# The loop's 4 MB weight transfers issued by two queues in turn, with a shorter ring, earlier homes and a rewritten last group

### What does this kernel compute?

```python
h = rmsnorm(x, mix_norm[l])
z = h @ w_in[l]
y_pool = pool_mixer(z_pool, pool_w[l], pool_scale[l]) @ w_branch_pool[l]
y_attn = dsa_attention(q, k, v, qi, z_ki, z_wi, rel_bias) @ w_branch_attn[l]
merged = gates[:, :, 0] * y_pool + gates[:, :, 1] * y_attn
x = x + merged @ w_out[l]
h2 = rmsnorm(x, ffn_norm[l])
# moe(h2): combine is zero for the experts a token didn't choose
for e in range(N_EXPERTS):                       # 32 experts
    gu = hf @ w1[e] + b1[e]                      # w1[e] is 1024 x 2048 float32, 8 MB
    act = (g_ * sigmoid(SWIGLU_ALPHA * g_) * (u_ + 1.0))
    out = out + combine[:, e:e + 1] * (act @ w2[e] + b2[e])   # w2[e] is 1024 x 1024, 4 MB
return rmsnorm(x + out, final_norm)
```

### Which lines change?

Five things are done. The ring has three slots instead of seven, and the first two homes (each 2 MB) lie in room of their own, so that their transfers are issued during the mixer part, after ring loads 12 and 14, and the third ahead of ring load 24. In the loop, now five groups, the 4 MB transfers are issued in turn by SP and by GpSimd. The last group of four experts is written out with 2 MB transfers from SP; of the last expert's, the last of w1 and the last of w2 are cut in halves of 1 MB, and its w2 is laid out by halves of columns. The last expert's result goes through one float32 matmul per accumulator instead of three in the split form. The final norm is dealt out over ACT and DVE in another order. The code for tokens beyond 64 slots follows suit and isn't executed here unless an expert has more than 64 tokens.

```diff
-FRING = 7
+FRING = 3
...
-        first = [o_masks, o_bias + 3 * CHUNK, o_bias, o_gates, o_bias + CHUNK, o_bias + 2 * CHUNK,
-                 o_split, o_split + CHUNK, o_hT, o_xs]
+        first = [o_early, o_early + CHUNK, o_masks, o_gates, o_bias, o_bias + CHUNK, o_split, o_split + CHUNK, o_hT, o_xs]
...
# sync
+                    if use in (12, 14):
+                        c = (use - 12) // 2
+                        chunk(0, c, place[c], chunk_loaded[c])
...
+                    if use == 24:
+                        sp.wait_ge(hmax_ready, 2 * NH)
+                        sp.wait_ge(piece_used, P_BA)
+                        chunk(0, 2, place[2], chunk_loaded[2])
...
             former_use = (
-                ((hmax_ready, 2 * NH), (piece_used, P_BA)),
-                ((low_ready, 42),),
-                ((logit_read, NH), (low_ready, 44)),
                 ((merged, 4),),
-                ((low_ready, 48),),
+                ((logit_read, NH), (low_ready, 50)),
                 ((low_ready, 52),),
+                ((piece_used, N_PIECES - 2),),
                 ((piece_used, N_PIECES),),
                 ((piece_used, N_PIECES),),
-                ((parts_done, 1),),
                 ((gather_done, 1),),
             )
...
             def load_group(r, g):
-                for c in range(TURNS * QUADS):
+                for c in range(0, TURNS * QUADS, 2):
                     i = slots[c % QUADS]
                     sp.wait_ge(chunks_used, (r * NE + g * GROUP) * STEPS + 4 * (c - QUADS + 1))
                     sp.dma_start(quad[i], w12[g * GROUP + c // 3, c % 3, :, :]).then_inc(quad_loaded[i], 16)
 
-            with sp.Fori(FIRST, NE // GROUP) as g:
+            with sp.Fori(FIRST, GROUPS - 1) as g:
                 load_group(0, g)
+
+            for c in range(GROUP * CHUNKS):
+                e, j, i = NE - GROUP + c // CHUNKS, c % CHUNKS, halves[c % (2 * QUADS)][0]
+                former = 2 * (c - 2 * QUADS + 1) if c >= 2 * QUADS else 4 * (c // 2 - QUADS + 1)
+                sp.wait_ge(chunks_used, (NE - GROUP) * STEPS + former)
+                if e < NE - 1 or j < CHUNKS - 3:
+                    chunk(e, j, place[i], chunk_loaded[i])
+                elif j == CHUNKS - 2:
+                    sp.dma_start(place[i], w2_last[0, :, :]).then_inc(chunk_loaded[i], 16)
+                else:
+                    src, loaded = (w12[e, j // 2, :, CHUNK:], tail_loaded[0]) if j == CHUNKS - 3 else (w2_last[1, :, :], tail_loaded[1])
+                    sp.dma_start(place[i][:, 0:SLOT], src[:, 0:SLOT]).then_inc(chunk_loaded[i], 16)
+                    sp.dma_start(place[i][:, SLOT:CHUNK], src[:, SLOT:CHUNK]).then_inc(loaded, 16)
...
# gpsimd
+            def load_group(r, g):
+                for c in range(1, TURNS * QUADS, 2):
+                    i = slots[c % QUADS]
+                    pool.wait_ge(chunks_used, (r * NE + g * GROUP) * STEPS + 4 * (c - QUADS + 1))
+                    pool.dma_start(quad[i], w12[g * GROUP + c // 3, c % 3, :, :]).then_inc(quad_loaded[i], 16)
+
+            with pool.Fori(FIRST, GROUPS - 1) as g:
+                load_group(0, g)
...
# tensor
+            def last_expert():
...
+                scatter_even(u)
+                pe.wait_ge(act_ready, u + 1)
+                for c in range(4):
+                    ins = nc.tensor.transpose(GA[:, c * P:(c + 1) * P], act[:, c * P:(c + 1) * P], ident)
+                ins.then_inc(actT_done, 1)
+                pe.wait_ge(actT_ready, u + 1)
+                for c, bk in enumerate((UA, YT)):
+
+                    for k in range(0, KD, 2):
+                        if k % 4 == 0:
+                            w = loaded_step(0, GROUPS - 1, GROUP - 1, KD + 2 * c + k // 4).rearrange("p (k n) -> p k n", k=4)
+                        if c and k == KD // 2:
+                            pe.wait_ge(tail_loaded[1], 16)
+                        for part, kk in ((lo, k), (hi, k + 1)):
+                            a_k = actT[:, (kk % 4) * P + (kk // 4) * SLOTS:(kk % 4) * P + (kk // 4 + 1) * SLOTS]
+                            ins = mm(bk[part, :], a_k, w[:, kk % 4, :], start=k == 0, stop=k == KD - 2)
+                        if k % 4:
+                            ins.then_inc(chunks_used, 1)
+                pe.wait_ge(gT2_ready, 2)
+                for c in range(2):
+                    pe.wait_ge(y_low, 2 * u + c + 1)
+                    for b in range(TB):
+                        mm(YSUM[2 * b + c][:, :], gT2[:, b * P:(b + 1) * P], yl[c], start=False, stop=True,
+                           skip_group_check=True).then_inc(scattered, 1)
```

More of the change, by code:

```diff
@@ L191, in hybrid_block @@
         count = at("count", o3 + 2048 + 456, 1, i32, 1)
+        gT2 = at("gT2", o_masks + D, SEQ)
+        yl = [at(f"yl{c}", o_masks + D + SEQ + c * HALF, HALF) for c in range(2)]
+        junk = at("junk", o_xs, TB * D).rearrange("p (b d) -> p b d", b=TB)
         o_bias = top[0]
@@ L196, in hybrid_block @@
         ring = new("ring", FRING * SLOT).rearrange("p (r n) -> p r n", r=FRING)
+        o_early = top[0]
+        top[0] += 2 * CHUNK
         o_gates = top[0]
@@ L200, in hybrid_block @@
         o_split = top[0]
-        wh = new("wh", LOOK * PIECE, f32r).rearrange("p (i n) -> p i n", i=LOOK)
-        wl = new("wl", LOOK * PIECE, f32r).rearrange("p (i n) -> p i n", i=LOOK)
+        wh, wl = [], []
+        for i in range(0, LOOK, 2):
+            for tiles, name in ((wh, "wh"), (wl, "wl")):
+                tiles += [new(f"{name}{i + j}", PIECE, f32r) for j in range(2)]
         o_hT = top[0]
@@ L263, in hybrid_block @@
         b1_high, b1_split = sem("b1_high"), sem("b1_split")
+        tail_loaded = [sem(f"tail_loaded{i}") for i in range(2)]
+        gT2_done, gT2_ready, out_ready = sem("gT2_done"), sem("gT2_ready"), sem("out_ready")
+        scaled_ready = sem("scaled_ready")
         iota_ready = sem("iota_ready")
@@ L270, in hybrid_block @@
         END = FIRST * GROUP * CHUNKS
-        first = [o_masks, o_bias + 3 * CHUNK, o_bias, o_gates, o_bias + CHUNK, o_bias + 2 * CHUNK,
-                 o_split, o_split + CHUNK, o_hT, o_xs]
-        assert len(first) == PLACES and o_masks + SLOT == o3 and o_xs + SLOT == o1 and FRING == 7
+        first = [o_early, o_early + CHUNK, o_masks, o_gates, o_bias, o_bias + CHUNK, o_split, o_split + CHUNK, o_hT, o_xs]
+        assert len(first) == PLACES and o_masks + SLOT == o3 and o_xs + SLOT == o1 and o_early == o_bias + 2 * CHUNK
         place = [at(f"place{i}", off, CHUNK) for i, off in enumerate(first)]
         quad = [at(f"quad{i}", o_bias + 2 * i * CHUNK, 2 * CHUNK) for i in range(QUADS)]
-        order = [c % PLACES for c in range(4 * PLACES)] + [1, 5, 2, 4, 3, 6, 7, 8]
-        assert len(order) == END
+        order = [c % PLACES for c in range(END - 2 * QUADS)] + [0, 1, 4, 5, 3, 6, 7, 8]
         plan = []
@@ L283, in hybrid_block @@
             plan.append((i, len(uses) + 1, uses[-1] if uses else None))
[L284 to L287, removed]
+        halves = plan[END - 2 * QUADS:]
+        slots = [(first[halves[2 * n][0]] - o_bias) // (2 * CHUNK) for n in range(QUADS)]
+        assert sorted(slots) == list(range(QUADS))
+        for n, (i, _, _) in enumerate(halves):
+            assert first[i] == o_bias + (2 * slots[n // 2] + n % 2) * CHUNK
         gain_free = 2 * (1 + max(c for c, i in enumerate(order) if first[i] == o_masks))
@@ L366, in _ @@
                 with sp.Fori(1, ROUNDS) as r:
-                    with sp.Fori(0, NE // GROUP) as g:
+                    with sp.Fori(0, GROUPS) as g:
                         load_group(r, g)
-            for q in range(4):
-                b, half = q // 2, slice(q % 2 * HALF, (q % 2 + 1) * HALF)
-                sp.wait_ge(h_ready, 2 * TB + q + 1)
+            for b, c, ready, n in ((0, 1, out_ready, 1), (1, 1, h_ready, 2 * TB + 1),
+                                   (1, 0, out_ready, 2), (0, 0, h_ready, 2 * TB + 2)):
+                half = slice(c * HALF, (c + 1) * HALF)
+                sp.wait_ge(ready, n)
                 sp.dma_start(out[b * P:(b + 1) * P, half], hs[:, b, half]).then_inc(out_saved, 16)
@@ L423, in _ @@
             pool.dma_start(gfin, final_norm.partition_broadcast(P)).then_inc(gfin_loaded, 16)
+            def load_group(r, g):
[5 more added lines that the diff above has]
+                load_group(0, g)
+            pool.wait_ge(count_ready, 1)
+            most = pool.value_load(count[0:1, 0:1], min_val=0, max_val=SEQ)
+            with pool.If(most > SLOTS):
+                with pool.Fori(1, ROUNDS) as r:
+                    with pool.Fori(0, GROUPS) as g:
+                        load_group(r, g)
         @block.scalar
@@ L646, in _, with expert_group @@
-            experts_round(0)
+            def expert_group(r, g, final=False):
+                for i in range(GROUP):
+                    u = r * NE + g * GROUP + i
+                    a.wait_ge(gclip_ready, u + 1)
```

(181 more changed lines are left out.)

123 lines of the change are left out of this document (31 added, 92 removed).

### Where does the old version spend its time?

How to read it: one execution, slowest core, us unless ns; L and a number is a source line. 1 busy time by engine, 2 the same in 40 slices (tenths; PEclk the granted TensorE clock), 3 DMA queues, 4 the chain that set the end, 5 groups by cost and what they waited for, 6 DMA issues and landing times.

```text
span 1114.4 us, 12364 instructions
## 1 busy us (share of the span) xinstructions
PE 1021.7 (92%) x5014; PEld 507.5 (46%) x5014; DVE 301.1 (27%) x682; ACT 220.4 (20%) x377; POOL 18.2 (2%) x26
## 2 busy tenths in 40 slices
PE   5999999999999999898988888898989898989896
PEld 5987776434343434343434343434343343434343
DVE  4866576221212121212121211112121211111212
ACT  5555644111111111111111111011111110111112
POOL 1200020000000000000000000000000000000000
PEclk9999999999999999999999999999999999999998
DMA  9954379999999999999999999999999999999992
GB/s 346 349 190 151 114 285 392 427 427 426 428 426 418 426 437 431 430 428 431 433 433 432 431 431 432 432 429 433 431 432 429 433 433 433 433 429 432 431 432 103
DMA packets 31407, 437.23 MB, mean 392 GB/s; under 512 B 2905, under 2 KB 4113, under 8 KB 15761
## 3 DMA queue, kind: packets, MB, share of 16 engines
q1 hardware_dynamic: 29920, 431.53, 91.9%
q0 software_dynamic: 1168, 5.01, 1.1%
q10 hardware_dynamic: 288, 0.25, 0.1%
HBM read 435.73 MB, written 2.11 MB: 393 GB/s over the span
## 4 chain that ended last, share of the span: by engine, by line
PE 63%; DMA 32%; DVE 2%; issue 1%; ACT 1%; SPq 0%; DVEq 0%; ACTq 0%
DMA quad<-in_w 31%; PE bank L1291 26%; PE bank L1334 13%; PE bank L1016 6%; PE bank L1017 5%; PE bank L1018 5%; PE bank L1250 3%; PE bank L1207 1%; DMA ring<-in_w_in 1%; PE bank L1317 1%; PE bank L1300 0%; ACT r L616 0%; PE bank L1308 0%; PE bank L1006 0%; ACT r L637 0%
## 5 line engine op out<-in xcount | busy, mean ns | idle before, releaser
L1291 PE MATMUL bank<-quad,r 128*64 128x512 f32 x1536 | 348.3, 609 | 39.5 <-DMA quad<-in_w 39.5
L1291 PEld LDWEIGHTS bank<-quad,r 128*64 128x64 f32 x1536 | 116.0, 140 | 257.2 <-issue 240.8
L1334 PE MATMUL bank<-quad,r 128*64 128x512 f32 x768 | 170.1, 595 | 13.5 <-issue 8.8
L957 DVE TENSOR_SCALAR r<-bank 128x512 f32<-128x512 f32 x32 | 22.1, 692 | 415.5 <-PE bank L1291 415.5
L973 DVE TENSOR_TENSOR ysl<-bank,ysh 64x512 fp32r<-64x512 f32 x64 | 44.1, 688 | 300.8 <-ACT ysh L643 299.8
L630 ACT ACTIVATE r<-r 128x512 f32<-128x512 f32 x32 | 20.2, 631 | 480.2 <-DVE r L957 480.2
L1291 PE MATMUL bank<-place,r 128*64 128x512 f32 x512 | 111.8, 594 | 1.2 <-ACT r L616 1.2
L1334 PEld LDWEIGHTS bank<-quad,r 128*64 128x64 f32 x768 | 61.3, 137 | 108.6 <-issue 108.6
L643 ACT ACTIVATE ysh<-bank 64x512 fp32r<-64x512 f32 x64 | 37.9, 592 | 232.8 <-PE bank L1334 232.0
L680 DVE TENSOR_TENSOR wl<-ring,wh 128x1024 fp32r<-128x1024 f32 (+1 forms) x52 | 64.2, 1243 | 46.3 <-ACT wh L463 45.7
L1250 PEld LDWEIGHTS bank<-r,hs 128*128 128x128 f32 x544 | 63.3, 192 | 14.4 <-issue 13.7
(11 more groups left out here) (193 smaller groups left out, 783.5 us busy)
## 6 DMA issues: line engine op xcount, KB each, us to landing
quad<-in_w SPq DMA_DIRECT2D x72, 4096.0 KB, 29.9
place<-in_w SPq DMA_DIRECT2D x48, 2048.0 KB, 16.2
ring<-in_w_in SPq DMA_DIRECT2D x16, 1024.0 KB, 13.1
ring<-in_w_out SPq DMA_DIRECT2D x4, 1024.0 KB, 4.9
ring<-in_w_branch_pool SPq DMA_DIRECT2D x2, 1024.0 KB, 5.0
ring<-in_w_branch_attn SPq DMA_DIRECT2D x2, 1024.0 KB, 4.9
ring<-in_w_in SPq DMA_DIRECT2D x2, 768.0 KB, 10.4
xs<-in_x SPq DMA_DIRECT2D x2, 512.0 KB, 5.4
```

The source lines that it names most:

```text
L957: nc.vector.tensor_scalar(gclip, GA[:, :], LIMIT, None, ALU.min).then_inc(gclip_ready, 1)
L1291: ins = mm(bk[part, :], xgT[i // 2 % 2][:, k, own], w[:, c1:c1 + HALF], start=False, stop=k == KD - 1)
L1334: ins = mm(YT[part, :], a_k, w[:, kk, c1:c1 + HALF], start=k == 0, stop=k == KD - 1)
```

### What were the times without the change?

| | before |
|---|---|
| median of 3 runs | 1116.76 us (1115.7 to 1117.56) |
| the profiled execution, its own time | 1116.21 us |
| its span in the trace | 1114.4 us |
| PE busy | 1021.7 us, 92% |
| DVE / ACT / POOL busy | 301.1 / 220.4 / 18.2 us |
| moved by DMA | 437.23 MB, mean 392 GB/s |
| granted TensorE clock, mean | 0.988 |

### What happened to the run time?

About level: a run takes 0.46% less time than it did.

| | before | changed |
|---|---|---|
| median of 5 runs | 1116.84 us (1115.7 to 1117.56) | 1111.48 us (1110.78 to 1112.86) |
| ratio, 95% interval | | 0.9954 (0.994 to 0.9969) |
| the profiled execution, its own time | 1116.21 us | 1110.78 us |
| its span | 1114.4 us | 1109.1 us |
| PE busy | 1021.7 us | 1022.4 us |

The change makes the kernel 5.4 us faster, by 0.3 to 0.6%. The forecast was 20.3 us, and a range from 1089 to 1106 us.

A forecast was written before the change was run, and what follows sets the result against it. Transfers bound the kernel from about 150 us, so the last byte of the experts' weights plus the compute behind it sets the end. Saving 8 us at the start and 12 at the end: 1116.8 - 20 = 1096.5 us, between 1089 and 1106.

The forecast's parts named there:

- First term: At the start, three 2.1 MB transfers moved into idle DMA time end the weight stream near 1083 instead of 1091 us: 8 us.
- The ring of three: In the shortened ring, loads should still be ahead of PE, which needs 1 MB in about 6 us; perhaps 1 to 2 us of stalls.
- Second term: Behind the last byte, cut transfers and one float32 scatter matmul per accumulator leave 11 us of work instead of 23.4: saves 12 us.
- The two queues at nothing: In the loop, alternating queues was priced at nothing: engines are already busy at 1.00 and one more queue adds no engine.
- The way to a slower kernel: Transfers through GpSimd's queue run below 430 GB/s or start late; thirty, each 1 us longer, cost 30 us: 1126 us; slower: 0.06.

### Why was the prediction wrong?

The main cause of the measured outcome is the rewritten last group. Put alone into the kernel before, together with the reordered final norm, it gave 1111.34 us against 1116.88 us, 5.5 us, as much as the whole change (5.4 us). The early homes (a home is the buffer that a transfer fills) and the second queue, which were also changed, nearly cancel. The second queue alone, in the kernel before, cost 6.1 us (1122.99 us); beside the new last group it costs 1.0 to 1.6 us (1112.37 against 1111.34 us with the old homes, 1111.48 against 1109.87 us with the new), and the early homes with the shorter ring give 0.9 to 1.5 us back (1111.48 against 1112.37 us, 1109.87 against 1111.34 us). The spreads of these small pairs overlap, so their direction is likely and their size isn't settled; the two large effects stand clear of the spreads. The early homes alone, without the new last group, were not run.

Within the last group the traces give positions, and no run takes its pieces apart. Compared with the kernel before, the last w1 product of the changed kernel ends 3.3 us earlier, the scatter behind w2 is 3.1 us shorter, and norm and store are 1.2 us longer. The scatter's share follows from its duration, 3.6 instead of 6.7 us. For w1 the likely reason is the size of the transfers: before, PE stood until 1083.2 us for a transfer of 4 MB, half of the last w1 at once, and with 2 MB transfers the work on its first half can begin sooner. That is argued and not shown.

**What bounds the kernel: right up to the last group.** The forecast said that the DMA engines are busy without a break and that the end is the end of the weight stream plus what is computed behind it. Between 300 and 1000 us the changed kernel moves 430 GB/s at a share of 1.00, like the kernel before. But in its last group the last byte no longer sets the end: in the profiled execution PE waits for no weights after 971.3 us.

**First term, 8 us from transfers of the first weights moved into idle time: wrong, the stream ends no earlier.** This is the larger failed step. The forecast supposed that nine homes, 18.9 MB, would be full when the first expert starts near 191 us, and compared the end that follows from it (1083 us; 191 + 893 is in fact 1084) with the end measured before (1091 us), without working out how full the homes of before were at 191 us. They were nearly as full: up to 190 us the kernel before moves 48.8 MB and the changed one 49.4 MB; the 0.7 MB between them are 1.6 us at 430 GB/s, not 8. Nor was the supposed filling reached. An estimate: of the 437.3 MB in all, 34.6 MB are not experts' weights and 1.6 MB of those are moved later, which leaves some 16.4 MB of weights by 190 us, 2.5 MB or 6 us less than 18.9 MB.

The reason lies in when homes come free, and not in idle engines. Two of the three transfers do go out early, at 61.8 and 70.9 us instead of from 145.3 us on; the third, at 145.2 us, goes out no earlier than the first one did before. The kernel before then has three to move, and they keep its engines busy (share 1.01 from 150 to 160 us) about until the fourth home comes free, which it does at 161.6 us before and at 161.5 us now. So what was moved early was work for which there was time: with less left to do, the share falls to 0.72 and 0.78 between 150 and 170 us, and by 170 us both have moved 41.3 MB. The shorter ring takes a part of the lead already before that. The changed kernel moves 16.3 MB in its first 60 us (271 GB/s) instead of 20.5 MB (341 GB/s), and its last ring load goes out at 155.7 us instead of 126.8 us. The ring of three, feared to stall PE for 1 to 2 us, stalled nothing: PE is busy for 176.3 of the first 190 us in both. The stream ends near 1092 us in both, part of the small lead being lost to the 2 MB transfers of the last group, at 427 GB/s between 1000 and 1060 us instead of 433.

**Second term, 12 us at the end: 5.3 us in size, right in the cheaper scatter and wrong in what sets the end of w1.** Behind the stream's end near 1092 us the kernel before works 22.4 us, counted as 23.4, and the changed one 17 us, counted as 11. Three of its pieces were too small.
- The forecast let the last w1 product end 7.9 us ahead of the end of the stream, as if PE sat waiting for each cut piece. That would be 1084 us; it ended at 1087.05 us, 3 us later. PE had no wait for weights after 971.3 us. From 1000 to 1060 us it was busy 58.0 us of 60, where it had been 54.75 us before. It entered the last group with data ahead of it and its own 26.8 us an expert set the pace (w2 to w2 over two experts: 1011.98 to 1065.65 us). The cuts to 1 MB brought nothing to an engine that wasn't waiting. With one queue in the same kernel PE waited again until 1078.69 us and w1 ended 1.3 us earlier, at 1085.8 us. So the second queue may have a share in this, but not the whole: with the last group alone in the kernel before, and one queue, the last wait ended at 1056.39 us and w1 at 1088.0 us (in its slowest run, 1112.82 us).
- The scatter was counted as a copy and two float32 matmuls, 2.6 us, but the program does all four matmuls behind w2, and they took 3.64 us.
- Norm and store were counted as 5 us, less than the 5.9 us that the kernel before shows. They took 7.1 us.

What was right in it are the cheaper scatter, which takes 3.6 us behind w2 instead of 6.7 us, and the step from w1 to w2, counted as 4.3 us and measured as 4.26 us.

**The two queues at nothing: right for the rate, wrong for the order.** The forecast argued that engines at a share of 1.00 can't be sped up by one more queue. The two queues alone in the kernel before moved 431 GB/s between 500 and 1000 us, as one queue did. The Trainium skill says the same in "DMA: Bandwidth & Descriptors", section "Issuing engines are not separate DMA queues": transfers run on the same 16 engines whichever engine issues them, and interleave; the trace agrees with the unchanged 431 GB/s. What the forecast left out is what interleaving does to the transfer needed first. With the two queues alone the wait for the last half of w1 ended at 1090.49 us instead of 1083.26 us, although the stream ended within 1 us of its old place. That is 7.2 us for the transfer that everything behind it waits for; from there to the end the two kernels take nearly the same (30.6 and 31.1 us), so it accounts for the 6.1 us of the kernel's time. By the Trainium skill, "DMA: Bandwidth & Descriptors", section "Queues, rings and completion order", each engine serves the queues that have work in turn, a packet at a time; the 7.2 us agree with that, but no run here looks at single packets. In the changed kernel the last four experts' weights come through one queue, and there the second queue cost 1.6 us (1111.48 against 1109.87 us), less clearly.

**The way to a slower kernel** that the forecast named, transfers through GpSimd's queue that run slow or start late, didn't come: in the changed kernel they land 29.6 us after their issue and those of SP 30.2 us (medians). The cost of the second queue came in another way.

### What carries over to other kernels?

Count the bytes that have arrived by the moment at which the consumer starts, in both versions, before pricing an earlier start of a stream; earlier first transfers are worth nothing if the homes behind them come free no sooner. And look at which home sets the pace: here it was the fourth, free at 161.5 us whatever was sent before. Transfers needed one after the other belong in one queue here: a second one added no rate to full engines (431 GB/s with either), and it delayed the first for the sake of the next, which cost 6.1 us where the last transfers of the stream were shared out. And before cutting the last transfers, work out whether the consumer would still be waiting there once the other parts of the change are in.

### What did the runs show of the hardware that was not expected?

- One queue carries a wait to everything behind it. Two homes exchanged in the order, so that one transfer waited for the home filled five transfers earlier instead of nine, left the DMA engines at shares of 0.94 and 0.95 for 82 us in the two kernels tried; taking the exchange back alone gave 4.9 us (1117.24 to 1112.37 us) in one kernel and 5.6 us (1116.94 to 1111.34 us) in another.
- Of four stores issued close behind one another one issue is long. Before, the first store was issued at 1108.45 us and the last when its rows were ready, at 1111.6 us. In the changed kernel the rows are ready between 1103.8 and 1104.7 us, but SP issues the last store at 1106.2 us, as one issue took 1.34 us:

```profile
L400 SPq DMA_DIRECT2D out<-hs x4: 351/442/1342, 1103.9 to 1106.2; - x4
```

The three numbers are the shortest, median and longest duration of an issue in ns. In the other traces with the new norm the longest is 1.8 to 2.0 us, in the two with the old norm 0.8 us. As the stores also come in another order, the traces don't show that closeness is the reason. The norm itself became shorter, 2.6 us from the last matmul to the last row instead of 3.1 us; norm and store together became 1.2 us longer.
